# A two-layer trunk with a mixture of experts: VectorE computes every low half of a weight, GpSimd none

## The chip, the cores and the metric

One NeuronCore of one Trainium2 chip runs the kernel. The metric is the device time of one execution in microseconds, the median of three executions of the same program.

## The reference, cut to what matters

Two layers over 256 tokens of width 1024, everything in float32. Layer 0 ends in a dense SwiGLU, layer 1 in a top-2-of-8 mixture of experts.

```python
for i in range(DEPTH):                                  # 2
    hn = rmsnorm(h, norm_mix_g[i])
    proj = hn @ w_in[i]                                 # 1024 x 3584
    g_a, g_b = jnp.split(jax.nn.sigmoid(proj[..., c1:]), 2, axis=-1)
    y_a = conv_branch(u_conv, ...)                      # GLU, 31 taps, LayerNorm, silu, @ w_conv_pw
    y_b = ssm_branch(u_ssm, ...)                        # scan, gelu, @ w_ssm_glu
    h = h + (g_a * y_a + g_b * y_b) @ w_out[i]
    h = h + cross_attention(rmsnorm(h, norm_xattn_g[i]), mem_n, w_q[i], w_kv[i], w_o[i])
    hn = rmsnorm(h, norm_ffn_g[i])
    h = h + (swiglu if i % 2 == 0 else moe_swiglu)(hn, ...)   # experts: 8 x (1024 x 7168, 3584 x 1024)
return rmsnorm(h, final_norm_g)
```

## The kernel before

**Two halves of a weight.** A float32 product is made of three matmuls in the float32r format. A weight tile that has come from memory into `ring` is split in two: ScalarE copies it rounded into `w_hi` (the high half), and then VectorE or GpSimd subtracts, `w_lo = ring - w_hi` (the low half). TensorE multiplies high by high (line 726), low weight by high activation (727) and high weight by low activation (728). Most products with weights run so; the keys and values of the attention don't.

**The trunk** (both layers without the experts). `make_plan` (line 105) writes the order of all TensorE work out by hand and gives each weight chunk of 128x2048 a name for the engine of its low half, `"dve"` (VectorE) or `"pool"` (GpSimd). Of the 97 chunks that are split, GpSimd has 28: in each layer four of the gates (`gt`, the first chunk of each, done between the steps of the scan), two each of `za` and `ya`, two of `w_out`, two of `w_q` and two of `w_o`. `Splitter.to` makes the halves: ScalarE's at line 618, the low ones at line 621. Three chunks of `w_hi` and `w_lo` are in flight. Each engine has one instruction stream in order, and `split.upto(name)` (line 623) puts into it the splits of all chunks up to two beyond what `name` needs, ahead of that engine's wait for the result of `name`. So a low half of VectorE stands at a fixed place between its other work; GpSimd's stood in GpSimd's own stream. In the scan, which runs in eight steps a layer, VectorE does rotations, scans and 31x3 convolution taps (line 498), and GpSimd does sums and differences (2066, 2078, 2079, 2087, 2088) that VectorE and TensorE wait for. SyncE loads a chunk into a place of `ring` once the low half of the chunk three before is made.

**The expert loop.** All four engines and SyncE run a loop of eight equal rounds, one for each expert. A round takes 42 chunks of 1 MB, each loaded into one of seven places (`ring`, `memT`, `v`, two parts of `trigT`), in 84 halves of 128x1024 (`EH`). ScalarE rounds a half at line 639 and the low half is made at line 642; six halves of `w_hi` and `w_lo` are in flight. `ELOW` (line 215) names the engine of each: of every eight halves GpSimd had the last two, 20 of the 84, and VectorE 64. In the order of `LOOP` a round has ten `gu` tasks (gate and up, four halves and 24 matmuls each), the first `down` (16 halves of six matmuls), four `gu`, the second `down` (12 halves), and four small products that scatter the result into `h`. After a `gu` ScalarE applies silu (1353) and VectorE multiplies (1926); after every second one TensorE transposes (1064), ScalarE makes `a_hi` (1358) and VectorE `a_lo` (1934). The program takes a load of a chunk (line 582) only when the low half of the chunk seven before is made (`e_low_wait`). In its stream VectorE has, ahead of each product 1926, the low halves of the next four.

At the end of a round VectorE adds (1944, 1959), finishes, and begins the next with four small comparisons (1913, 1917) that choose the tokens. TensorE gathers the next expert's tokens at line 1010.

Of the kernel before, what the change touches and what calls it, by code (L numbers as in the profile page):

```python
# [27 lines left out]
P = 128  # L28
T = 256
TT = T // P  # L30
D = 1024
# [15 lines left out]
NE = 8  # L47
BLK = 512
# [10 lines left out]
C1 = C0 + G * GH  # L59
# [21 lines left out]
class Plan:  # L81
# [9 lines left out]
    def add(self, names, chunks=()):  # L91

        self.names += names
        for i, (src, split, low) in enumerate(chunks):
            if i < len(chunks) - 1:
                self.part += 1
                done = ("part", self.part)
            else:
                done = ("mm", self.first + len(self.names))
            self.chunks.append((src, split, low, done))  # L100
        for name in names:
            self.bound[name] = len(self.chunks)


def make_plan():
    plan = Plan()
    add = plan.add
    shared = ("dve", "pool")
    for l in range(L):
        for i in range(4):  # L110
            add([("hT", l, i)])
        for kind, n0 in (("cg", CW), ("ca", 0), ("us", C0)):
            for i in range(2):
                add([(kind, l, i)], [(("c", "w_in", l, n0 + 256 * i), True, "dve")])
        for kind in ("bd", "ct"):
            for r in range(2):
                add([(kind, l, r)])
        if l == 0:
            for i in range(4):
                add([("memT", i)])  # L120
        for p in range(PAIRS):
            for s in range(2):
                add([("bu", l, p, s)])
            kind, n = FILLERS[p]
            if kind == "k":
                for i in range(2):
                    add([("k", l, n, i)], [(("c", "w_kv", l, BLK * n + 256 * i), False, None)])
            elif kind == "v":
                add([("v", l, n, t) for t in range(TT)], [(("a", "w_kv", l, D + BLK * n, c), False, None) for c in range(2)])
            else:  # L130
                add([("gt", l, n, t) for t in range(TT)],
                    [(("a", "w_in", l, C1 + BLK * n, c), True, ("pool", "dve")[c]) for c in range(2)])
        add([("mean", l)])
        for n in range(2):
            for kind, n0, low in (("zg", D, "dve"), ("za", 0, "pool")):
                if n == 0 and kind == "za":
                    add([("var", l)])
                add([(kind, l, n, t) for t in range(TT)], [(("a", "w_ssm_glu", l, n0 + BLK * n, 0), True, low)])
            if n == 0:
                add([("rs", l)])  # L140
        for n in range(2):
            add([("ya", l, n, t) for t in range(TT)], [(("a", "w_conv_pw", l, BLK * n, 0), True, "pool")])
        for i in range(4):
            add([("mT", l, i)])
        for n in range(2):
            add([("out", l, n, t) for t in range(TT)],
                [(("a", "w_out", l, BLK * n, c), True, shared[c]) for c in range(2)])
        for i in range(4):
            add([("hT2", l, i)])
        for kind, h in ATTENTION:  # L150
            add([(kind, l, h)], [(("c", "w_q", l, HD * h), True, shared[h % 2])] if kind == "q" else ())
        for n in range(2):
            add([("o", l, n, t) for t in range(TT)], [(("a", "w_o", l, BLK * n, c), True, shared[c]) for c in range(2)])
        for i in range(4):
            add([("hT3", l, i)])
        if l == 0:
            for b in range(FBLK + 1):
                if b < FBLK:
                    add([("fgu", b, t) for t in range(TT)], [(("fgu", b, c), True, "dve") for c in range(2)])
                if b >= 1:  # L160
                    add([("fT", b - 1)])
                if b in FPIECE_END:
                    k = FPIECE_END.index(b)
                    lo = FPIECE_END[k - 1] if k else 0
                    add([("fdn", k, t, n) for t in range(TT) for n in range(2)],
                        [(("fdn", c), True, "dve") for c in range(lo, b)])
    add([("rt",)])
    add([("pos",)])
    loop = Plan(len(plan.names), plan.part)
    add = loop.add  # L170

    def gu(b):
        add([("gu", b)], [(("egu", b, c), True, None) for c in range(2) for _ in range(2)])

    def down(k):
        lo, hi = EPIECES[k]
        add([("edn", k, n) for n in range(2)], [(("edn", c), True, None) for c in range(lo, hi) for _ in range(2)])

    gu(0)
    for b in range(1, EBLK):  # L180
        gu(b)
        if b % 2 == 0:
            add([("eT", b // 2 - 1)])
        if b == EPIECES[0][1] + 1:
            down(0)
    add([("eT", EBLK // 2 - 1)])
    add([("gT",)])
    down(1)
    for t in range(TT):
        for n in range(2):  # L190
            add([("add", t, n)])
    return plan, loop
# [6 lines left out]
FPIECE_END = (4, 8, 11)  # L199
EPIECES = ((0, 8), (8, 14))  # L200
TRUNK, EXPERT = make_plan()
PLAN, LOOP = TRUNK.names, EXPERT.names
AT = {name: i for i, name in enumerate(PLAN)}
# [5 lines left out]
EH = len(ECHUNKS)  # L209
EC = EH // 2  # L210
HSLOTS = 2 * SPLITS
AHEAD_H = 4
assert EC % RAW_E == 0 and EH % HSLOTS == 0

ELOW = ["pool" if u // 2 % 4 == 3 else "dve" for u in range(EH)]
SPLIT_AT = [n for n, ch in enumerate(CHUNKS) if ch[1]]
LOW_COUNT = {}
for _who in ("dve", "pool"):
# [2 lines left out]
LOW_TOTAL = {who: sum(1 for n in SPLIT_AT if CHUNKS[n][2] == who) for who in ("dve", "pool")}  # L221
ELOW_PER = {who: ELOW.count(who) for who in ("dve", "pool")}
ELOW_COUNT = [ELOW[:u + 1].count(ELOW[u]) for u in range(EH)]

# [18 lines left out]
def trunk_kernel(nc, a, out):  # L243
    with ExitStack() as ctx:
        def sb(name, shape, dt=F32):
            return ctx.enter_context(nc.sbuf_tensor(name, shape, dt))

        def sem(name):
            return ctx.enter_context(nc.semaphore(name))
# [107 lines left out]
        over = sb("over", [P, 1], I32)  # L357
# [101 lines left out]
        over_ready = sem("over_ready")  # L459
# [138 lines left out]
        def e_low_wait(eng, it, u):  # L598
            who = ELOW[u % EH]
            n = LOW_TOTAL[who] + ELOW_COUNT[u % EH] - (ELOW_PER[who] if u < 0 else 0)  # L600
            eng.wait_ge(low_done[who], it * ELOW_PER[who] + n)

        class Splitter:
# [25 lines left out]
            def expert(self, it, u):  # L629
# [5 lines left out]
                if self.who == "hi":  # L635
# [3 lines left out]
                    self.eng.activation(hi, src, ACT.Copy).then_inc(hi_done, 1)  # L639
                elif ELOW[u] == self.who:  # L640
                    self.eng.wait_ge(hi_done, i2 * EH + (len(SPLIT_AT) + u + 1))
# [1341 lines left out]
        def _(pool):  # L1983
# [35 lines left out]
            split = Splitter(GP, "pool")  # L2019
# [20 lines left out]
            def h_rms():  # L2040
                for t in range(TT):
                    note(ssq_ready, 3 if t == 0 else 1)
                    link(GP.tensor_tensor(rstd[:, t:t + 1], ssq[:, t, 0:1], ssq[:, t, 1:2], ALU.add))
                    link(GP.tensor_scalar(rstd[:, t:t + 1], rstd[:, t:t + 1], 1.0 / D, RMS_EPS, ALU.mult, ALU.add))
                    GP.tensor_tensor(rstd[:, t:t + 1], rstd[:, t:t + 1], neg_half[:, 0:1], ALU.pow).then_inc(rstd_ready, 1)
# [7 lines left out]
            for l in range(L):  # L2053
# [20 lines left out]
                for p in range(PAIRS):  # L2074
                    kind, n = FILLERS[p]
# [39 lines left out]
            for t in range(TT):  # L2115
                GP.tensor_tensor(hn[:, t, :], hn[:, t, :], fgain, ALU.mult).then_inc(gained_ready, 1)

            def expert(it):
                for u in range(HSLOTS, EH + HSLOTS):
                    split.expert(it, u)  # L2120

            split.first_experts()
            pool.wait_ge(over_ready, 1)
            most = pool.value_load(over[0:1, 0:1], min_val=0, max_val=T)
            with pool.Fori(0, NE) as e:
                expert(e)
            with pool.If(most > P):
                with pool.Fori(0, NE) as e:
                    expert(e + NE)
            h_rms()  # L2130


# [22 lines left out]
```

## Time and profile before

| | before |
|---|---|
| median of three executions | 2105.66 us (2104.10 to 2106.63) |
| span of the profiled execution | 2103.4 us |
| TensorE busy | 1858.9 us (88%) |
| VectorE busy | 1699.1 us (81%) |
| ScalarE busy | 1117.0 us (53%) |
| GpSimd busy | 963.2 us (46%) |
| mean granted TensorE clock | 0.952 of full |

The span goes from the first to the last instruction of one profiled execution; the median stands 2.3 us above it. A busy time is the sum over an engine's instructions with their waiting inside them, so an instruction that has been started and held up by something is busy too. TensorE's ends are modelled, and its matmuls overlap: the distance from one start to the next is the better measure of its pace. The eight rounds of the expert loop follow each other at 135.2 us and make up 1081.6 us of the span; the trunk ahead of them takes about 1010 us.

### The profile page before, as it was taken

The page shows a single profiled execution, that of the slowest core. Times are in us where ns is not written, and L with a number is a line of the kernel's source. Part 1 is how long each engine was busy: PE and PEld are TensorE (multiplying, and loading weights), DVE is VectorE, ACT ScalarE, POOL GpSimd, SP SyncE. Part 2 cuts the span into 40 slices and gives each one's busy share as a digit, 9 for nine tenths or more (in the row PEclk, how much of TensorE's full clock was granted, in tenths as well). Part 3 has the DMA queues.
Part 4 walks back from the last instruction along what each step waited for, and adds up shares of the span by engine and source line. Part 5 has one row for each costly group of instructions (what it writes and reads, how often), then busy time and mean ns, then how long its engine had stood idle before and what let it go on. Part 6 is the DMA issues. An engine that isn't in the chain of part 4 may idle for free.

```text
span 2103.4 us, 27579 instructions
## 1 busy us (share of the span) xinstructions
PE 1858.9 (88%) x8555; PEld 1487.6 (71%) x8555; DVE 1699.1 (81%) x1830; ACT 1117.0 (53%) x1334; POOL 963.2 (46%) x838
## 2 busy tenths in 40 slices
PE   6768778999988887898999999999999999899996
PEld 6546557788876565687777777777777777677774
DVE  6799983455566998734898999989999899899997
ACT  4212234344342223343676776767767677677674
POOL 4855543299202545342443553534435345344442
PEclk9888889999999888998999999999999999999999
DMA  7223343346543323445798999999989999899994
GB/s 214 81 82 98 101 141 123 126 161 199 182 140 120 100 81 120 131 150 160 252 360 293 337 336 295 356 323 314 362 268 357 337 299 361 276 353 338 295 363 149
DMA packets 355167, 480.42 MB, mean 228 GB/s; under 512 B 11628, under 2 KB 295684, under 8 KB 355092
## 3 DMA queue, kind: packets, MB, share of 16 engines
q1 hardware_dynamic: 353536, 476.10, 67.5%
q0 software_dynamic: 736, 2.13, 0.4%
q10 hardware_dynamic: 820, 1.26, 0.2%
q8 instruction: 38, 0.62, 0.1%
q14 instruction: 37, 0.30, 0.0%
HBM read 478.40 MB, written 1.05 MB: 228 GB/s over the span
## 4 chain that ended last, share of the span: by engine, by line
DVE 38%; PE 33%; issue 18%; POOL 6%; ACT 3%; DVEq 1%; DMA 1%; ACTq 0%; POOLq 0%; SPq 0%
DVE w_lo L642 18%; PE ps L726 9%; PE ps L727 8%; PE ps L728 8%; DVE arena L498 3%; DVE w_lo L621 2%; DVE arena L1926 2%; DVE a_lo L1934 1%; DVE arena L1629 1%; PE ps L729 1%; PE ps L730 1%; PE ps L731 1%; POOL w_lo L621 1%; DVE h L1959 1%; DVE arena L1913 1%
## 5 line engine op out<-in xcount | busy, mean ns | idle before, releaser
L726 PE MATMUL ps<-w_hi,x_hi 128*128 128x512 f32 x1264 | 521.0, 412 | 106.3 <-DVE w_lo L621 43.5
L727 PE MATMUL ps<-w_lo,x_hi 128*128 128x512 f32 x1264 | 504.2, 399 | 0.0
L728 PE MATMUL ps<-w_hi,x_lo 128*128 128x512 f32 x1264 | 504.2, 399 | 0.0
L726 PEld LDWEIGHTS ps<-w_hi,x_hi 128*128 128x128 f32 x1264 | 245.5, 194 | 182.8 <-DVE w_lo L621 46.8
L642 DVE TENSOR_TENSOR w_lo<-ring,w_hi 128x1024 fp32r<-128x1024 f32 x230 | 332.7, 1500 | 11.1 <-DVE a_lo L1934 5.2
L639 ACT ACTIVATE w_hi<-ring 128x1024 fp32r<-128x1024 f32 x288 | 290.4, 1054 | 40.7 <-PE ps L728 38.0
L618 ACT ACTIVATE w_hi<-ring 128x2048 fp32r<-128x2048 f32 x97 | 185.5, 1914 | 215.5 <-PE ps L728 144.2
L726 PE MATMUL ps<-w_hi,a_hi 128*128 128x512 f32 x696 | 280.9, 404 | 19.7 <-DVE w_lo L642 12.2
L642 DVE TENSOR_TENSOR w_lo<-trigT,w_hi 128x1024 fp32r<-128x1024 f32 x160 | 277.8, 1783 | 7.1 <-DVE arena L1926 3.6
L642 POOL TENSOR_TENSOR w_lo<-ring,w_hi 128x1024 fp32r<-128x1024 f32 x64 | 201.7, 3172 | 177.5 <-ACT w_hi L639 177.5
L728 PEld LDWEIGHTS ps<-w_hi,x_lo 128*128 128x128 f32 x1264 | 244.4, 193 | 53.9
L727 PEld LDWEIGHTS ps<-w_lo,x_hi 128*128 128x128 f32 x1264 | 245.9, 195 | 49.4 <-issue 1.7
L727 PE MATMUL ps<-w_lo,a_hi 128*128 128x512 f32 x696 | 275.4, 396 | 0.0
L728 PE MATMUL ps<-w_hi,a_lo 128*128 128x512 f32 x696 | 274.8, 395 | 0.0
L621 DVE TENSOR_TENSOR w_lo<-ring,w_hi 128x2048 fp32r<-128x2048 f32 x69 | 168.5, 2442 | 88.3 <-ACT w_hi L618 86.0
L621 POOL TENSOR_TENSOR w_lo<-ring,w_hi 128x2048 fp32r<-128x2048 f32 x28 | 129.6, 4630 | 169.0 <-ACT w_hi L618 168.9
L639 ACT ACTIVATE w_hi<-trigT 128x1024 fp32r<-128x1024 f32 x192 | 194.1, 1054 | 23.3 <-PE ps L728 23.3
L726 PEld LDWEIGHTS ps<-w_hi,a_hi 128*128 128x128 f32 x696 | 133.4, 192 | 59.8 <-DVE w_lo L642 22.6
L642 POOL TENSOR_TENSOR w_lo<-memT,w_hi 128x1024 fp32r<-128x1024 f32 x32 | 79.2, 2494 | 197.9 <-ACT w_hi L639 197.9
L498 DVE SCALAR_TENSOR_TENSOR arena<-arena,taps 128x256 f32<-128x256 f32 x180 | 160.4, 933 | 3.3 <-DVE arena L1610 3.3
L642 POOL TENSOR_TENSOR w_lo<-v,w_hi 128x1024 fp32r<-128x1024 f32 x32 | 95.4, 3003 | 144.0 <-ACT w_hi L639 144.0
L728 PEld LDWEIGHTS ps<-w_hi,a_lo 128*128 128x128 f32 x696 | 133.2, 191 | 28.9
(276 smaller groups left out, 2957.0 us busy)
## 6 DMA issues: line engine op xcount, KB each, us to landing
ring<-in_moe_w_gate_up SPq DMA_DIRECT2D x214, 512.0 KB
trigT<-in_moe_w_gate_up SPq DMA_DIRECT2D x112, 512.0 KB
trigT<-in_moe_w_down SPq DMA_DIRECT2D x40, 1024.0 KB
ring<-in_moe_w_down SPq DMA_DIRECT2D x40, 1024.0 KB
memT<-in_moe_w_gate_up SPq DMA_DIRECT2D x64, 512.0 KB
v<-in_moe_w_gate_up SPq DMA_DIRECT2D x64, 512.0 KB
ring<-in_w_in SPq DMA_DIRECT2D x28, 1024.0 KB
ring<-in_ffn_w_gate_up SPq DMA_DIRECT2D x44, 512.0 KB
```

What stands on the lines that cost most here:

```text
L498: return E.scalar_tensor_tensor(conv[:, c, :], src, w, conv[:, c, :], ALU.mult, ALU.add)
L618: self.eng.activation(w_hi[:, m % SPLITS, :], ring[:, n % RAW, :], ACT.Copy).then_inc(hi_done, 1)
L621: self.eng.tensor_tensor(w_lo[:, m % SPLITS, :], ring[:, n % RAW, :], w_hi[:, m % SPLITS, :].bitcast(F32), ALU.subtract).then_inc(low_done ...
L639: self.eng.activation(hi, src, ACT.Copy).then_inc(hi_done, 1)
L642: self.eng.tensor_tensor(lo, src, hi.bitcast(F32), ALU.subtract).then_inc(low_done[self.who], 1)
L726: pe.matmul(o, hi, w_h, start=start, stop=False)
L727: pe.matmul(o, hi, w_l, start=False, stop=False)
L728: return pe.matmul(o, lo, w_h, start=False, stop=stop)
L729: pe.matmul(o, w_h, hi, start=start, stop=False)
L730: pe.matmul(o, w_h, lo, start=False, stop=False)
L731: return pe.matmul(o, w_l, hi, start=False, stop=stop)
L1926: V.tensor_tensor(h1[:, b % 4, :], sil[:, b % 4, :], o[:, 256:512], ALU.mult).then_inc(h1_ready, 1)
```

## The change

Every low half that was GpSimd's becomes VectorE's, in the trunk by the plan's names and in the experts by `ELOW`. GpSimd's expert loop, which did nothing else, is gone, with its waits and its read of `over`. GpSimd keeps its sums in the scan, its tables, the small steps of the norms, and its DMAs. VectorE's stream takes each new low half at the place where its own order (`upto`, `ahead`) puts it. Nothing else is moved, and the same arithmetic is done.

```diff
-    shared = ("dve", "pool")
+    shared = ("dve", "dve")
...
-                    [(("a", "w_in", l, C1 + BLK * n, c), True, ("pool", "dve")[c]) for c in range(2)])
+                    [(("a", "w_in", l, C1 + BLK * n, c), True, "dve") for c in range(2)])
...
-            for kind, n0, low in (("zg", D, "dve"), ("za", 0, "pool")):
+            for kind, n0, low in (("zg", D, "dve"), ("za", 0, "dve")):
...
-            add([("ya", l, n, t) for t in range(TT)], [(("a", "w_conv_pw", l, BLK * n, 0), True, "pool")])
+            add([("ya", l, n, t) for t in range(TT)], [(("a", "w_conv_pw", l, BLK * n, 0), True, "dve")])
...
-ELOW = ["pool" if u // 2 % 4 == 3 else "dve" for u in range(EH)]
+ELOW = ["dve"] * EH
...
-            def expert(it):
-                for u in range(HSLOTS, EH + HSLOTS):
-                    split.expert(it, u)
-
-            split.first_experts()
-            pool.wait_ge(over_ready, 1)
-            most = pool.value_load(over[0:1, 0:1], min_val=0, max_val=T)
-            with pool.Fori(0, NE) as e:
-                expert(e)
-            with pool.If(most > P):
-                with pool.Fori(0, NE) as e:
-                    expert(e + NE)
             h_rms()
```

## Rows read from the trace of the kernel before

**Rows 1.** Stages: us; PE, PEld, DVE, ACT, POOL busy (instructions); clock, DMA share, GB/s.
```profile
92.00:240.00 148.00, 108.71 (x426) 78.30 (x427) 137.19 (x233) 36.93 (x50) 83.85 (x58) 0.84 0.29 94
...
1227.60:1362.80 135.20, 127.95 (x576) 102.16 (x575) 124.39 (x99) 96.56 (x112) 59.77 (x20) 1.00 0.96 326
...
1903.60:2038.80 135.20, 127.94 (x576) 102.17 (x575) 124.40 (x99) 96.59 (x112) 59.80 (x20) 1.00 0.96 326
```

**Rows 2.** Timeline of VectorE in one pair of gu tasks: start, us, instruction [idle before].
```profile
1316.39 0.41 DVE L1926 TENSOR_TENSOR arena<-arena,ps 128x256 f32<-128x256 f32 x1
1317.03 4.57 DVE L642 TENSOR_TENSOR w_lo<-ring,w_hi 128x1024 fp32r<-128x1024 f32 x2 [0.23 <-DVE arena L1926]
1321.51 0.41 DVE L1926 TENSOR_TENSOR arena<-arena,ps 128x256 f32<-128x256 f32 x1
1322.23 0.69 DVE L1934 TENSOR_TENSOR a_lo<-ps,a_hi 128x512 fp32r<-128x512 f32 x1 [0.31 <-DVE arena L1926]
1323.14 2.94 DVE L642 TENSOR_TENSOR w_lo<-ring,w_hi 128x1024 fp32r<-128x1024 f32 x2 [0.22 <-DVE a_lo L1934]
1326.00 2.35 DVE L642 TENSOR_TENSOR w_lo<-memT,w_hi 128x1024 fp32r<-128x1024 f32 x2
1328.27 0.41 DVE L1926 TENSOR_TENSOR arena<-arena,ps 128x256 f32<-128x256 f32 x1
```

**Rows 3.** Timeline of GpSimd, the same pair and the start of the round.
```profile
1280.80 4.77 POOL L642 TENSOR_TENSOR w_lo<-memT,w_hi 128x1024 fp32r<-128x1024 f32 x2 [18.29 <-ACT w_hi L639]
...
1317.52 6.34 POOL L642 TENSOR_TENSOR w_lo<-ring,w_hi 128x1024 fp32r<-128x1024 f32 x2 [5.54 <-ACT w_hi L639]
```

**Rows 4.** Timeline of VectorE at the start of the round.
```profile
1280.25 0.34 DVE L1913 TENSOR_SCALAR arena<-arena 128x128 f32<-128x128 f32 x1
1280.78 2.50 DVE L1913 TENSOR_SCALAR arena<-arena 128x128 f32<-128x128 f32 x1 [0.19 <-DVE arena L1913]
```

**Rows 5.** Timeline of TensorE in the same round: pace, and the waits in front of instructions.
```profile
1251.78 0.66 PE L1064 MATMUL ps<-ident,arena 128*128 128x128 f32 x4 [0.91 <-DVE arena L1926]
...
1273.18 3.70 PE L1097 MATMUL ps<-arena 128*128 128x512 f32 x8 [1.26 <-DVE arena L1944]
1276.32 0.79 PE L726 MATMUL ps<-w_hi,x_hi 128*128 128x512 f32 x1
...
1337.74 0.39 PE L726 MATMUL ps<-w_hi,a_hi 128*128 128x512 f32 x1
...
1344.31 0.39 PE L728 MATMUL ps<-w_hi,a_lo 128*128 128x512 f32 x1
1345.41 0.50 PE L726 MATMUL ps<-w_hi,a_hi 128*128 128x512 f32 x1 [0.71 <-DVE w_lo L642]
```

**Rows 6.** Groups by line in the same round: busy, mean ns | idle before, what ended it.
```profile
L642 DVE TENSOR_TENSOR w_lo<-ring,w_hi 128x1024 fp32r<-128x1024 f32 x29 | 41.6, 1485 | 1.3 <-DVE a_lo L1934 0.7 <-DVE arena L1926 0.5 <-DVE h L1959 0.2
L639 ACT ACTIVATE w_hi<-ring 128x1024 fp32r<-128x1024 f32 x37 | 37.4, 1054 | 5.7 <-PE ps L728 5.0 <-ACT arena L1363 0.6
```

**Rows 7.** Stages of 5.2 us with loads of down and of gate and up (columns as Rows 1).
```profile
1232.80:1238.00 5.20, 5.20 (x25) 4.29 (x24) 4.98 (x4) 4.12 (x6) 2.22 (x1) 1.00 1.04 406
1310.80:1316.00 5.20, 5.20 (x24) 4.30 (x24) 4.98 (x5) 4.11 (x6) 1.18 (x1) 1.00 1.10 349
```

**Rows 8.** Timeline of VectorE in layer 0 of the trunk: scan steps and LayerNorm.
```profile
115.51 4.99 DVE L498 SCALAR_TENSOR_TENSOR arena<-arena,taps 128x256 f32<-128x256 f32 x5 [0.24 <-DVE arena L1610]
...
133.86 9.18 DVE L498 SCALAR_TENSOR_TENSOR arena<-arena,taps 128x256 f32<-128x256 f32 x5 [0.24 <-DVE arena L1610]
...
252.03 2.29 DVE L621 TENSOR_TENSOR w_lo<-ring,w_hi 128x2048 fp32r<-128x2048 f32 x1
...
271.27 12.96 DVE L1699 TENSOR_SCALAR arena<-ident,arena 128x128 f32<-128x128 f32 x2 [0.98 <-POOL arena L2094]
```

**Rows 9.** Timeline of GpSimd in the same stretches of layer 0.
```profile
138.08 4.68 POOL L621 TENSOR_TENSOR w_lo<-ring,w_hi 128x2048 fp32r<-128x2048 f32 x1
...
275.14 9.01 POOL L621 TENSOR_TENSOR w_lo<-ring,w_hi 128x2048 fp32r<-128x2048 f32 x2
```

## The prediction, made before the changed kernel was run

> **What bounds the kernel now.** I read the times by stage first. The round of the expert loop is the unit that counts: it lasts 135.20 us, is the same to a few hundredths from one to the next, and there are eight, so half of the kernel is one number times eight. In it TensorE is shown busy for 127.95 us and VectorE for 124.39 us; ScalarE has 96.56 us and GpSimd only 59.77 us in 20 instructions [rows 1]. Nobody is idle enough to be called a bystander but ScalarE and GpSimd. Then I read the timelines of that round side by side, because a busy share can't tell work from being held.
>
> The reader should see this in them. VectorE's low half of 128x1024 has two durations. Two in a row take 2.35 us, which is a step of 1.14 us each (2.27 us from the start of these two to the product behind them); another two take 4.57 us [rows 2]. The long ones lie where GpSimd makes its own low halves: 6.34 us for two of them, from 1317.52 us on, over VectorE's 4.57 us and the start of its 2.94 us [rows 2, 3]. It isn't special to that instruction: of two equal comparisons of 128x128 at the start of the round one takes 0.34 us, and the other, begun together with a low half of GpSimd, 2.50 us; there GpSimd itself needs 4.77 us for two, about 2.4 us each [rows 3, 4]. So a low half on GpSimd stops VectorE for about as long as GpSimd runs alone, some 2.3 us, while VectorE would have made the same half in 1.14 us. The products that read PSUM (0.41 and 0.69 us) have one duration everywhere and aren't stopped.
>
> The Trainium skill says the same of the mechanism ("Trainium Architecture — The Big Picture", section "What this means for kernel authors"): VectorE and GpSimd share a pair of ports to SBUF and hold them exclusively, not in shares. The 0.34 and 2.50 us of [rows 4] agree.
>
> TensorE is not at its own pace either. Undisturbed, 29 steps from 1337.74 to 1344.31 us make 0.2266 us for a matmul, and then the next waits for a low half: 1345.41 instead of 1344.54 us [rows 5]. The clock is granted in full in the whole loop [rows 1].
>
> **The change in the expert loop.** It removes 20 instructions of GpSimd a round and adds 20 low halves to VectorE. The wait of each (for `w_hi`) is one that ScalarE has met long before, and the load that waits for a low half waits for the same event from another engine. What remains is three demands on a round:
>
> *VectorE.* In a pair of `gu` tasks, from product to product, 11.88 us pass (1316.39 to 1328.27), with six low halves and two of GpSimd beside them [rows 2]. The first two take 4.57 instead of 2.35 us, the next two 2.94 instead of 2.35 us: 2.81 us of being held. Take these away and add two halves at 1.14 us: 11.88 - 2.81 + 2.28 = 11.35 us. For the whole round: ten pairs of GpSimd's halves save 2.8 us and cost 2.28 us each, and the held comparisons give back another 2.2 to 4 us [rows 4]; of 135.20 us VectorE is idle for 10.8 us [rows 1], part of it unavoidable steps of 0.2 to 0.3 us between dependent instructions. The demand is at most 124.39 - 28 - 3 + 22.8 + 10.8 = 127.0 us.
>
> *TensorE.* A round has 504 large matmuls: 504 x 0.2266 = 114.2 us. Seven groups of transposes cost 0.45 us each from the last matmul before to the regular pace after, 3.2 us; two gathers of 16 matmuls 1.8 us each, 3.6 us; the scatter and its change of format, 1273.18 to 1276.32 us and 0.4 us behind it, 3.5 us; the small transpose 0.2 us. Together 124.7 us. Two waits on short chains, 0.91 and 1.26 us with some 0.2 us of latency each [rows 5], make 127.2 us. The rest to 135.2 us, 8.0 us, are about a dozen waits for low halves, of which the 0.71 us of [rows 5] is one. Both short chains begin with VectorE being late with low halves that are stretched today, so up to 1 us of them goes as well. In a pair of `gu` tasks TensorE needs 48 x 0.2266 + 0.45 = 11.33 us, against VectorE's 11.35 us: a tie. I add back 0.6 us of waits for that.
>
> *Loads.* A chunk is 1.049 MB. With loads of gate and up the queues run at 349 GB/s, with those of down at 406 GB/s, both with the DMA engines full [rows 7]. A round has 28 and 14 of them: 29.4 / 0.349 + 14.7 / 0.406 = 84.1 + 36.2 = 120.3 us. In the long run of `gu` tasks a pair needs 4.19 / 0.349 = 12.0 us of loads in 11.35 us; that deficit of 0.65 us over five pairs, 3.3 us, is covered by the seven places: six of them filled are 6 x 2.84 us = 17 us of work ahead (a chunk is a quarter of a pair's 11.35 us).
>
> So the round goes to 127.2 - 1.0 + 0.6 = 126.8 us, set by TensorE with VectorE right behind. Bounds: 125 us (TensorE with no wait) and 131 us (halfway back, if the tie costs 0.5 us at every `gu`). The loop gains 8 x 8.4 = 67 us, between 34 and 82 us.
>
> **The change in the trunk.** Twenty-eight chunks move. GpSimd holds VectorE for about 4.6 us with each, VectorE makes one in 2.29 us [rows 8, 9].
>
> *The scan*, four chunks a layer. VectorE is the bound there: busy 137.19 of 148 us [rows 1]. Five taps take 4.99 us without and 9.18 us with a low half of GpSimd over them [rows 8, 9]: 4.2 us less, 2.2 us more for the half itself, 2.0 us for each of eight, 16 us. The half now stands right before the rotations, together with the one VectorE had already, so TensorE begins the gates' product later than with GpSimd's early half and ends it later as well, by about 4 us as I read the timeline. What is queued behind it on TensorE is the product of the step before, for which GpSimd waits one step later; by the timeline it comes just in time. If not, up to 4 us each in eight places, which would eat the gain: bounds of this term +10 us of loss and 18 us of gain.
>
> *LayerNorm and the two products around it.* In layer 0 two comparisons of line 1699 last 12.96 us: GpSimd issues four DMAs (until 275.14 us) and then makes two chunks in 9.01 us [rows 8, 9]. The chunks gone, VectorE is free at 275 us instead of 284 us, but TensorE goes on only behind `za`, which ends near 277 us: 7.5 us. The rest of the chain gives and takes: `y_lo` is held 4.6 us less and has 2.2 us more ahead of it, a product of `ya` now has its low half in line, three held instructions become short. I take 9 us for layer 0. In layer 1, where no DMAs stand ahead, I take 5 us.
>
> *`w_out`, `w_q`, `w_o`*, twelve chunks. They fall into VectorE's long waits for TensorE, and GpSimd's were early enough; only the small steps of two norms waited for GpSimd. I take 3 us in all, between -3 and +6 us.
>
> The trunk: 16 + 9 + 5 + 3 = 33 us of gain, between 12 and 42 us. The dense layer has no chunk that moves.
>
> **Sum.** Against the profile's own 2103.4 us: 67 + 33 = 100 us, 2003 us. The median stands 2.3 us above: 2005.7 us, and I say 2005 us.
>
> **Rivals.**
>
> *The loads become the bound.* For it: they are at a share of 0.96 already [rows 1], and the deficit in the `gu` stretch is real. Against it: they were late nowhere in the loop, ScalarE's idle time before a high half ends with TensorE [rows 6]. If places run out, a round would take what the loads need plus the stretches in which they stand still today, 120.3 + 10 = 130 us: 42 us from the loop, 30 us from the trunk, 2034 us. The Trainium skill ("DMA: Bandwidth & Descriptors", section "Where 436 GB/s comes from") puts the memory side of a core at about 358 GB/s. By it an estimate for the 44.0 MB of a round is 123 us, above the 120.3 us from rows; but 406 GB/s is in the trace, so the measurement decides.
>
> *VectorE ties and loses in the loop.* Its demand was bounded at 127 us, and each time that it is late TensorE waits with all that follows, as now. At 0.4 us for each of fourteen `gu` tasks a round is 132 us: 26 us from the loop, 25 us from the trunk, 2055 us.
>
> *Slower: the stretched low halves aren't GpSimd's doing.* The mean of a group is 1.49 us for 29 of them [rows 6], and over the round some 1.63 us. If DMA writes or ScalarE's reads stretched them, 20 more at 1.63 us come on top of a VectorE that is full: 124.39 + 10.8 + 32.6 = 167.8 us a round and some 260 us more in the loop, 2365 us. It would decide from 0.54 us a half on, what VectorE's 10.8 idle us can take. Against it speaks that the durations are of two kinds, not smeared, and [rows 4].
>
> *The change doesn't do what it says*: VectorE's stream would have to stop at a load that waits for it. That GpSimd ran ahead in its stream isn't needed by anybody; I see no such circle. One in a hundred.
>
> **How the numbers follow.** Forecast (2005 us, with its own range 1985 to 2025 us): 0.70. Loads: 0.12. Tie lost: 0.13. Slower: 0.04; no change, 0.01. The range of 8 in 10 takes the likeliest case and the loads, with their ends: 1985 to 2042 us. Faster by over 0.2% (about 4 us, what a measurement of this kernel can tell from no change) is 0.95, within it 0.01, slower 0.04.
>
> **What would show it.** A round of 126 to 128 us in the times by stage; the 84 low halves of VectorE in it with one duration, near 1.2 us, and the comparisons of line 1913 at 0.34 us; VectorE busy for 115 to 118 us; TensorE's waits for low halves below 1 us a round. DMA at 347 GB/s on the mean. In the trunk: taps of 5 us everywhere, line 1699 at 4 us in layer 0. The prediction is wrong if ScalarE waits for loads in the loop, or if low halves stay long with GpSimd silent.

## The result, and the profile after

| | kernel before | changed kernel |
|---|---|---|
| median of 3 runs, us | 2105.66 (2104.10 to 2106.63) | 2050.34 (2049.28 to 2051.73) |
| ratio | | 0.9738, 95% interval 0.9723 to 0.9754 |
| span of the profiled execution, us | 2103.4 | 2047.5 |
| first and last of the 32 additions to `h`, us | 1139.1, 2088.3 | 1097.1, 2032.8 |
| one round of the expert loop, us | 135.2 | 133.3 |

The kernel is faster by 55 us, not by 100 us. The additions of line 1959 close each round of the expert loop, four in 2.7 us, so their first and last place divide the gain: seven rounds take (2032.8 - 1097.1 - 2.7) / 7 = 133.3 us each, and by the first addition the changed kernel is 42.0 us ahead. So what lies ahead of the loop, together with the first round, gave 42 us, and the seven rounds behind it, 1.9 us each, gave 13 us. The first of the two is good to a few us only: in five executions that differ from the changed kernel by increments at the start of VectorE's stream alone, the first addition stands between 1095.8 and 1101.8 us. A round repeats better: 133.3 us here, 132.8 us with the loop shifted by 128 (below).

The times by stage of one round show who fills it (us; busy time of TensorE, its weight loads, VectorE, ScalarE, GpSimd with instructions; clock, DMA share, GB/s), to be read beside [rows 1]:

```profile
1182.30:1315.60 133.30, 128.02 (x575) 104.52 (x574) 114.31 (x118) 96.09 (x112) 0.00 (x0) 0.97 0.97 331
```

GpSimd is silent, and VectorE is busy for 114.3 instead of 124.4 us although it makes 20 more low halves. The groups by line of the same round show why; they answer to [rows 6], where the mean was 1485 ns:

```profile
L642 DVE TENSOR_TENSOR w_lo<-ring,w_hi 128x1024 fp32r<-128x1024 f32 x36 | 42.2, 1221 | 4.4 <-ACT w_hi L639 3.6 <-DVE h L1959 0.2 <-DVE a_lo L1934 0.2
L642 DVE TENSOR_TENSOR w_lo<-trigT,w_hi 128x1024 fp32r<-128x1024 f32 x24 | 28.3, 1221 | 1.4 <-ACT w_hi L639 0.7 <-DVE arena L1926 0.2
```

All 84 low halves last 1.22 us. The holding is gone as forecast, and yet the round isn't at 126.8 us. One number in the row of the stage is new: the clock is 0.97, where it was 1.00. TensorE's waits for low halves in a round were eight before (us in total, times, longest):

```profile
PE ps L726 <- DVE w_lo L642: 5.1, 8, 1.7
```

After, they are a single long one, beside two short ones on other chains:

```profile
PE ps L726 <- DVE w_lo L642: 4.5, 1, 4.5
PE ps L1097 <- DVE arena L1944: 0.6, 1, 0.6
PE ps L1064 <- DVE arena L1926: 0.2, 1, 0.2
```

The timeline of VectorE at a round's start names its source (start, us, instruction [idle before]). It stands where [rows 4] stood:

```profile
1234.48 2.36 DVE L642 TENSOR_TENSOR w_lo<-ring,w_hi 128x1024 fp32r<-128x1024 f32 x2 [0.22 <-DVE h L1959]
1239.21 0.34 DVE L1913 TENSOR_SCALAR arena<-arena 128x128 f32<-128x128 f32 x1 [2.37 <-issue]
1239.75 0.35 DVE L1913 TENSOR_SCALAR arena<-arena 128x128 f32<-128x128 f32 x1 [0.19 <-DVE arena L1913]
1243.64 0.35 DVE L1917 TENSOR_SCALAR arena<-arena 128x128 f32<-128x128 f32 x1 [3.54 <-issue]
...
1244.76 2.36 DVE L642 TENSOR_TENSOR w_lo<-memT,w_hi 128x1024 fp32r<-128x1024 f32 x2 [0.24 <-DVE arena L1917]
```

The comparisons themselves are short now, 0.34 us. But VectorE stands still twice, for 2.37 and 3.54 us, with "issue" as the reason: it waits for no engine and no transfer that the profile shows. Over the kernel this occurs seven times, once at each return to the top of the loop and not at the first entry:

```profile
DVE arena L1917 <- issue: 25.0, 7, 3.9
...
DVE arena L1913 <- issue: 15.8, 7, 2.6
```

And the table of DMA queues (packets, MB, share) has one row that changed. Before:

```profile
q14 instruction: 37, 0.30, 0.0%
```

After:

```profile
q14 instruction: 72, 0.59, 0.1%
```

That is 35 packets more, five for each of seven returns. What the standstill does to TensorE is in its timeline, after the change:

```profile
1241.20 0.39 PE L728 MATMUL ps<-w_hi,x_lo 128*128 128x512 f32 x1
1246.04 0.79 PE L726 MATMUL ps<-w_hi,x_hi 128*128 128x512 f32 x1 [4.45 <-DVE w_lo L642]
1246.63 0.63 PE L727 MATMUL ps<-w_lo,x_hi 128*128 128x512 f32 x1
1247.06 0.63 PE L728 MATMUL ps<-w_hi,x_lo 128*128 128x512 f32 x1
...
1251.69 0.39 PE L727 MATMUL ps<-w_lo,x_hi 128*128 128x512 f32 x1
1251.91 0.39 PE L728 MATMUL ps<-w_hi,x_lo 128*128 128x512 f32 x1
```

The stretch behind the wait, in the times by stage:

```profile
1246.04:1251.30 5.26, 5.26 (x12) 4.12 (x13) 5.04 (x6) 0.00 (x0) 0.00 (x0) 0.50 0.57 177
```

TensorE begins 4.61 us late (1246.04 against 1241.20 + 0.23). Then the step from one matmul to the next is 0.43 us instead of 0.227 us: the granted clock is 0.50 there, the lower of the two levels (1.2 GHz). Thirteen steps in 5.65 us instead of 2.95 us are 2.7 us more. Together that is 7.3 us a round.

### The profile page after: what moved, and what is told of

It is laid out like the page before. It is cut to its first block, busy times and chain, and to the rows that moved or that the text cites. A ratio compares the mean times of both kernels' runs of the same rounds, so it can differ in the third digit from the quotient of the medians.

```text
span 2047.5 us, 27558 instructions
## 1 busy us (share of the span) xinstructions
PE 1835.6 (90%) x8555; PEld 1493.0 (73%) x8555; DVE 1618.5 (79%) x2018; ACT 1114.2 (54%) x1334; POOL 373.7 (18%) x650
## 3 DMA queue, kind: packets, MB, share of 16 engines
q10 hardware_dynamic: 820, 1.26, 0.2%
## 4 chain that ended last, share of the span: by engine, by line
PE 55%; DVE 27%; issue 11%; ACT 2%; POOL 2%; DMA 1%; DVEq 1%; ACTq 0%; POOLq 0%; SPq 0%
PE ps L726 16%; PE ps L727 15%; PE ps L728 15%; DVE w_lo L642 9%; DVE arena L498 3%; DVE w_lo L621 3%; PE ps L729 1%; PE ps L730 1%; PE ps L731 1%; DVE arena L1629 1%; DVE h L1959 1%; DVE arena L1610 1%; PE ps L1064 1%; DVE a_lo L1934 1%; PE ps L795 1%
## 5 line engine op out<-in xcount | busy, mean ns | idle before, releaser
L726 PE MATMUL ps<-w_hi,x_hi 128*128 128x512 f32 x1264 | 519.1, 411 | 116.2 <-DVE w_lo L621 81.6
L642 DVE TENSOR_TENSOR w_lo<-ring,w_hi 128x1024 fp32r<-128x1024 f32 x294 | 346.9, 1228 | 35.5 <-ACT w_hi L639 28.7
L621 DVE TENSOR_TENSOR w_lo<-ring,w_hi 128x2048 fp32r<-128x2048 f32 x97 | 238.9, 2473 | 118.7 <-ACT w_hi L618 116.3
L726 PE MATMUL ps<-w_hi,a_hi 128*128 128x512 f32 x696 | 273.9, 394 | 3.3 <-DVE w_lo L621 3.3
L2043 POOL TENSOR_TENSOR rstd<-ssq 128x1 f32<-128x1 f32 x14 | 4.1, 291 | 1405.7 <-ACT hn L1151 1401.5
L642 DVE TENSOR_TENSOR w_lo<-trigT,w_hi 128x1024 fp32r<-128x1024 f32 x192 | 226.5, 1221 | 10.6 <-ACT w_hi L639 5.1
L727 PEld LDWEIGHTS ps<-w_lo,a_hi 128*128 128x128 f32 x696 | 131.2, 188 | 26.7
L498 DVE SCALAR_TENSOR_TENSOR arena<-arena,taps 128x256 f32<-128x256 f32 x180 | 133.0, 781 | 3.3 <-DVE arena L1610 3.3
L1353 ACT ACTIVATE arena<-ps 128x256 f32<-128x256 f32 x112 | 43.0, 384 | 163.0 <-PE ps L728 162.9
L642 DVE TENSOR_TENSOR w_lo<-memT,w_hi 128x1024 fp32r<-128x1024 f32 x96 | 113.2, 1220 | 7.3 <-ACT w_hi L639 5.0
```

The costliest lines, as they stand in the source:

```text
L498: return E.scalar_tensor_tensor(conv[:, c, :], src, w, conv[:, c, :], ALU.mult, ALU.add)
L621: self.eng.tensor_tensor(w_lo[:, m % SPLITS, :], ring[:, n % RAW, :], w_hi[:, m % SPLITS, :].bitcast(F32), ALU.subtract).then_inc(low_done ...
L642: self.eng.tensor_tensor(lo, src, hi.bitcast(F32), ALU.subtract).then_inc(low_done[self.who], 1)
L726: pe.matmul(o, hi, w_h, start=start, stop=False)
L727: pe.matmul(o, hi, w_l, start=False, stop=False)
L1353: nc.scalar.activation(sil[:, b % 4, :], o[:, 0:256], ACT.Silu).then_inc(sil_ready, 1)
```

## The experiments

The theory with which I began, called F in the expectations: VectorE's loop has become longer in instructions, 292 in the program as built instead of 252 (20 subtracts and 20 steps of the register from which a wait takes its value), so that its top is no longer held when it jumps back, and must be fetched again. The rivals: the length alone decides, wherever the loop stands (L); GpSimd's absence or the new order causes the stall (G); the round is bound at 133 us by something else, and the stall only shows that VectorE has time (B). Where a ratio or a range stands below, the number is the median of four or five executions; where none stands, it is of one. Executions of one kernel lie 2 to 5 us apart, and those of the kernel before had their median at 2105.1 to 2105.6 us each time.

### Shifting the loop by 128 and by 64 instructions

Against the changed kernel, 128 instructions that do nothing for anybody, at the very start of VectorE's stream:

```diff
             V.memset(half_pi[:, :], math.pi / 2)
+            for _ in range(128):
+                V.sem_inc(filler, 1)
             normalise(h, hn, rstd, rstd_ready, hn_ready)
```

> The changed kernel with 128 increments of a semaphore that nobody reads put on VectorE at 1.7 us of the span, where it idles 10.9 us for the first norm. No work in the rounds changes; only the place of VectorE's loop in its instruction stream moves by 128. Theory F (fetching: at each of the 7 returns to the top of VectorE's loop, instructions that were dropped are fetched again, and whether they were dropped depends on the loop's place as well as on its length, 292 instructions against 252 before): the two stalls of 2.4 and 3.5 us put down to issue at a round's start vanish, queue q14 goes from 72 packets back to about 37, TensorE's wait of 4.5 us and its 0.43 us matmul steps behind it vanish, a round falls from 133.3 to 126 to 127 us, the whole to 1996 to 2003 us. The Trainium skill (Runtime: NRT & Kernel Launch, Instruction fetch mechanics) gives blocks of 256 instructions and two of them held; by that a loop of 292 is held whole unless it begins in the last 36 places of a block, and a shift of 128 takes it out of them. Rival L (length alone: a loop of over 256 is always fetched again): no change, 133.3 us a round, 2047 to 2052 us. Rival B (the round is bound by something else at 133 us, and the stall only shows it): the stall may go, the round stays over 131 us.

Measured: 2048.46 us (ratio to before 0.9729, 0.9712 to 0.9745), 73 packets, and the stalls as they were. Taken alone this would have spoken for L or B. The second kernel has 64 in place of 128:

> The same with 64 increments instead of 128. Theory F: as with 128, since a shift of 64 also takes a start out of the last 36 places of a block of 256: 1996 to 2003 us, no stall. If the unit is smaller than 256 (the packets of q14 are of 8 KB, which would be 128 instructions), one of the two shifts may be as slow as the changed kernel and the other not. Rival L: 2047 to 2052 us with both.

Measured: 1997.2 us, 38 packets, not one stall of VectorE in the loop. It is the changed kernel with 64 useless instructions more, and it is 53 us faster. L is out, since the length is the same, and B is out, since the round is now 125.7 us ((1980.6 - 1097.8 - 2.7) / 7). F stands, but not with blocks of 256: with such blocks the shift of 128 would have cleared the loop as well. That one unit of 128 changes nothing and half of one changes everything points to units of 128.

### The kernel before, with a loop as long as that of the changed one

```diff
                     self.eng.tensor_tensor(lo, src, hi.bitcast(F32), ALU.subtract).then_inc(low_done[self.who], 1)
+                elif self.who == "dve" and not isinstance(it, int):
+                    for _ in range(2):
+                        self.eng.sem_inc(filler, 1)
...
+            for _ in range(28):
+                V.sem_inc(filler, 1)
```

> The kernel before, GpSimd still with its 20 low halves a round, but VectorE's loop made as long as that of the changed kernel: two increments of an unread semaphore in each place where the changed kernel has one more subtract with its register step (40 a round), and 28 of them ahead of the loop, so that it also begins at the same place. Theory F: the stalls of about 2.4 and 3.5 us at the round's start and the extra 35 packets of q14 appear although GpSimd still splits; a round goes from 135.2 to 139 to 143 us, the whole to 2130 to 2160 us. Rival G (the stall comes of GpSimd's absence or of the changed order of the low halves, not of the code): no stall, a round within 1 us of 135.2, 2104 to 2112 us.

Measured: 2121.27 us, 73 packets, and the stalls in the timeline of VectorE, here at the first two returns:

```profile
1148.60 0.35 DVE L1919 TENSOR_SCALAR arena<-arena 128x128 f32<-128x128 f32 x1 [2.67 <-issue]
1149.14 2.15 DVE L1919 TENSOR_SCALAR arena<-arena 128x128 f32<-128x128 f32 x1 [0.20 <-DVE arena L1919]
1152.64 0.35 DVE L1923 TENSOR_SCALAR arena<-arena 128x128 f32<-128x128 f32 x1 [1.35 <-issue]
...
1281.25 2.36 DVE L643 TENSOR_TENSOR w_lo<-ring,w_hi 128x1024 fp32r<-128x1024 f32 x2 [0.22 <-DVE h L1965]
...
1290.86 0.35 DVE L1923 TENSOR_SCALAR arena<-arena 128x128 f32<-128x128 f32 x1 [0.18 <-DVE arena L1923]
```

The same place in the kernel before, around the two comparisons of [rows 4]:

```profile
1277.97 2.36 DVE L642 TENSOR_TENSOR w_lo<-ring,w_hi 128x1024 fp32r<-128x1024 f32 x2 [0.22 <-DVE h L1959]
...
1283.58 2.07 DVE L1917 TENSOR_SCALAR arena<-arena 128x128 f32<-128x128 f32 x1 [0.30 <-DVE arena L1913]
1285.84 0.35 DVE L1917 TENSOR_SCALAR arena<-arena 128x128 f32<-128x128 f32 x1 [0.19 <-DVE arena L1917]
```

The cause is shown with all of GpSimd's work in place: G is out. The size was below what I expected, 137.4 us a round ((2104.5 - 1139.9 - 2.7) / 7) and not 139 to 143. The kernel before loses time at this place anyway, because GpSimd holds two of the comparisons there, 2.50 us [rows 4] and 2.07 us. From the end of the low halves to the end of the fourth comparison, 5.9 us pass in it (1280.25 to 1286.19) and 7.7 us here, at the same return (1283.52 to 1291.21): part of the standstill takes the place of being held.

### The trunk's part alone

All trunk chunks on VectorE, the loop with GpSimd's 20 halves as before. (GpSimd's count starts at 20, since no trunk chunk adds to it now.)

> Only the trunk's part of the change: all trunk low halves on VectorE, the expert loop as in the kernel before (GpSimd 20 of 84 low halves; its count of low halves starts at 20 by one increment, since no trunk half counts there now). The prediction's trunk term is -33 us (12 to 42); the two traces put the beginning of the second round's additions 42.0 us earlier, of which some 3 belong to the first round and its lead-in. Expected: 2062 to 2073 us, first addition at 1099 to 1106 us, rounds of 135.2 us, VectorE's loop of 252 instructions with no stall at its top, q14 37 to 39 packets. If the whole gain of the changed kernel were in the trunk and the loop gave nothing, it would be 2050.

Measured: 2071.32 us (ratio 0.9834, 0.9818 to 0.9851); rounds of 135.2 us, 36 packets, no stall; first addition at 1104.9 us against 1139.1 us. So the trunk gives 34.2 us by the medians too, and of the 42.0 us of the changed kernel the first round, which has no return ahead of it, gives the other 7.8 us (7.0 us in the run further down that has the loop's part alone).

### Two more shifts, for the size of a unit

Five packets at a return and the slow shifts 0 and 128 led to a theory with numbers, U: four units of 128 instructions are held, one of which is the next one; a loop that touches three units keeps its top, one that touches four loses it. With 292 instructions four are touched only from the last 35 places of a unit.

> The changed kernel with 36 unread increments ahead of the loop. Theory U, formed from shifts 0 (72 packets), 128 (73), 64 (38) and from the 5 extra packets of 8 KB, so 128 instructions each, at a return: VectorE holds 4 units of 128 instructions, one of them being the next one; a loop that touches 4 units loses its top, one that touches 3 keeps it. A loop of 292 touches 4 only if it begins in the last 35 places of a unit (93 to 127), so a shift of 36 must put it clear: 1995 to 2000 us, q14 37 or 38 packets, a round of 125.7 us. Rival W (some other dependence on the place, as a slow stretch of half of every 128): the shift of 36 may still be slow, 2046 to 2052 us.

> The same with 92 increments, the last shift that theory U still holds clear for every starting place that it allows: 1995 to 2000 us, q14 38 packets. Rival W: slow again before 128 is reached, 2046 to 2052 us.

Measured: 2000.42 us with 36 and 1995.13 us with 92, 37 packets both. So 36, 64 and 92 are clear, 0 and 128 are not. For an unknown starting place U calls all shifts from 36 to 92 safe; its two ends and its middle are. The edges of the slow stretch, 35 places wide by U, weren't looked for, so its width is not shown.

### Fewer instructions by joining low halves

```diff
+                elif c % 14 and not isinstance(it, int):
+                    if k == 1:
+                        m = u % HSLOTS // 2
+                        self.eng.wait_ge(hi_done, i2 * EH + (len(SPLIT_AT) + u + 1))
+                        self.eng.tensor_tensor(w_lo[:, m, :], raw_e[c % RAW_E][:, :], w_hi[:, m, :].bitcast(F32),
+                                               ALU.subtract).then_inc(low_done[self.who], 2)
                 elif ELOW[u] == self.who:
```

> No shift. VectorE's two low halves of a chunk become one subtract of 128x2048 that waits for the second high half, for 39 of the 42 chunks of a round: 253 instructions in the loop instead of 292, and the loop begins where that of the changed kernel begins. Theory U: 253 instructions touch at most 3 units from any place that the shifts allow (127 + 253 is 380, under 384), so no stall and 37 or 38 packets. The subtract takes about twice 1.22 us less one fixed part, 2.2 to 2.4 us, and the first low half of a chunk comes later by about one high half and one low half (1.1 + 1.2 us). If TensorE has that much lead, 1995 to 2002 us; if not, waits for low halves of up to 1 us per chunk appear, and a round goes up to 130 us, 2030 us in all. Rival L2 (the length counts, but the stall has nothing to do with held units): cannot say. Rival B: over 2040.

Measured: 2012.57 us (ratio 0.9560, 0.9544 to 0.9576), 36 packets, no stall at the return. The loop begins where that of the changed kernel begins; 39 instructions fewer in it are enough. So the shift itself isn't needed, and length and place both count. Its subtracts:

```profile
L644 DVE TENSOR_TENSOR w_lo<-ring,w_hi 128x2048 fp32r<-128x2048 f32 x15 | 34.1, 2288 | 5.8 <-ACT w_hi L639 5.5 <-DVE h L1965 0.3
```

The round is (1999.2 - 1103.9 - 2.7) / 7 = 127.5 us, 1.8 us longer than with single halves at full speed. TensorE shows 1.2 us of waits in it, for VectorE's joined halves and for the short chains, against 0.4 us; where the rest is stays open.

### A standstill of the same length, from ordinary work

Against the shift of 64, three reduces whose results nobody reads, around the first comparisons:

```diff
+                V.tensor_reduce(smx[:, 0, 0:1], h[:, :, :].rearrange("p t n -> p (t n)"), AX_X, ALU.max)
                 for t in range(TT):
                     llink(V.tensor_scalar(pickg[:, t, :], iota, slot[:, t, one(it)], gate[:, t, one(it)],
...
+                for j in range(2):
+                    V.tensor_reduce(smx[:, 1, j:j + 1], h[:, :, :].rearrange("p t n -> p (t n)")[:, 0:1600], AX_X, ALU.max)
                 for t in range(TT):
                     llink(V.tensor_scalar(pick[:, t, :], iota, slot[:, t, one(it + 1)], mask[:, t, one(it + 1)],
```

> The kernel with the shift of 64 (1997.2 us, no fetch at a return), with a standstill of the same length put in by ordinary work: one reduce over 128x2048 ahead of the first pick of a round and two over 128x1600 ahead of the next, all unread, together 5.4 to 6 us by the 692 ns of the 128x512 reduce in the trunk. It asks whether the 7.6 us a round between the two positions of the loop are the price of any such standstill of VectorE (TensorE's wait of 4.5 us and then its slow clock), or whether fetching costs beside it. Theory S (any standstill): TensorE waits about 4.5 us for low halves at the round's start and then makes matmul steps of 0.43 us for about 5 us, a round of 132 to 134 us, 2042 to 2055 us, 38 packets. Rival E (fetching costs by itself, as by the traffic of its packets): a round of 129 to 131 us, TensorE at full clock after the wait, 2020 to 2035 us.

Measured: 2049.97 us, 38 packets, a round of 133.1 us. The reduces take the place of the fetching in VectorE's timeline:

```profile
1237.75 2.28 DVE L1915 TENSOR_REDUCE smx<-h 128x1 f32<-128x2048 f32 x1
...
1240.98 3.54 DVE L1921 TENSOR_REDUCE smx<-h 128x1 f32<-128x1600 f32 x2 [0.15 <-DVE arena L1917]
```

and TensorE answers as it did to the fetching:

```profile
1246.83 0.80 PE L727 MATMUL ps<-w_hi,x_hi 128*128 128x512 f32 x1 [4.43 <-DVE w_lo L643]
1247.42 0.63 PE L728 MATMUL ps<-w_lo,x_hi 128*128 128x512 f32 x1
1247.85 0.63 PE L729 MATMUL ps<-w_hi,x_lo 128*128 128x512 f32 x1
```

So the price of a return is the price of 5.8 us in which VectorE makes no low half: 4.4 us of wait in TensorE, then matmuls at half the clock. The packets cost nothing beside that, to 0.2 us a round (133.1 against 133.3 us).

### The loop's part alone, and the best version

The kernel before with all 84 low halves of a round on VectorE, and with 92 increments ahead, which put its loop at the place of the shift of 64:

```diff
-ELOW = ["pool" if u // 2 % 4 == 3 else "dve" for u in range(EH)]
+ELOW = ["dve"] * EH
...
+            for _ in range(92):
+                V.sem_inc(filler, 1)
```

> Only the expert loop's part of the change: the trunk splits as before, VectorE makes all 84 low halves of a round, and 92 unread increments stand ahead of the loop, so that it begins at the same place as with the shift of 64 (the stream ahead of it is 28 shorter). The prediction's loop term was -67 us (34 to 82). Rounds of 135.2 and 125.7 us make 9.5 us a round, 76 us for eight: 2027 to 2033 us, first addition at 1130 to 1134 us (before 1139.1, one round of the eight lies ahead of it), no stall, 37 packets. If the two parts don't add up (the trunk's term was -34.2 us alone, both together with the shift -107.9), it would be off by more than 4 us.

Measured: 2031.34 us (ratio 0.9651, 0.9636 to 0.9666), 74.2 us below the kernel before, 37 packets, rounds of 125.7 us. With the trunk's 34.2 us that makes 108.4 us.

> The kernel of the shift of 64 again, with an interval: the version that beats both. Expected 1995 to 2000 us, a ratio to the kernel before of 0.947 to 0.950, the same profile as in the look.

Measured: 1997.62 us (1996.36 to 2001.15), ratio 0.9486 (0.9473 to 0.9499), 107.9 us below the kernel before. The two parts add up, and this version beats both kernels. A round of it, in the times by stage:

```profile
1230.25:1355.95 125.70, 125.25 (x576) 102.75 (x575) 113.51 (x118) 96.23 (x111) 0.00 (x0) 1.00 1.03 350
```

TensorE is busy for all but 0.45 us of it, at full clock. These are all the waits that it has there:

```profile
PE ps L1065 <- DVE arena L1929: 0.2, 1, 0.2
PE ps L1098 <- DVE arena L1947: 0.2, 1, 0.2
```

## Why the prediction was wrong, step by step

The direction was right, and the time was not: 2050.3 us lies above the range, which ended at 2042 us.

**The step that failed** is the one for VectorE in the loop: "The demand is at most 124.39 - 28 - 3 + 22.8 + 10.8 = 127.0 us", and with it "What remains is three demands on a round". It was a sum of durations of instructions and of idle time seen before. The busy part came out: 116.2 us in the sum, 114.3 us in the trace. The idle part, carried over as 10.8 us, was 19.0 us (133.3 - 114.3). The 40 places that the change adds to VectorE's loop had no price, since the trace of before shows none: there the first comparison follows the low halves without a gap [rows 4]. The fourth demand, fetching the top of the loop again, went from nothing to 5.9 us of standstill a return. That the loop's length and place bring it about is shown by the shifts and the shorter loop; that it does so by touching a fourth unit of 128 is theory U, which fits all runs and which none of them tests at its edge. Seven returns at 7.6 us (133.3 - 125.7) are 53 us, and 2050.3 - 53 = 1997 us, which is what the shift measured. I had named two ways of missing, the loads and a lost tie, and the time fell next to the second (2055 us); but that is luck, and it isn't that one. VectorE ties and loses nothing: where it isn't made to fetch, no low half is late. Neither of the two signs that I had named for being wrong appeared: ScalarE waits for no load in the round, and the low halves are short.

**The upper bound** of a round doesn't follow from its own words. 0.5 us at each of fourteen `gu` tasks are 7 us, and on top of the 126.2 us without the tie that is 133 us, not 131 us. A bound worked out so would all but have reached the 133.3 us measured, and for a reason that didn't occur.

**TensorE's 126.8 us a round** was 1.1 us too long. Without the fetching it is 125.7 us. The sum of its work, 124.7 us, stands; what the prediction took for about a dozen waits for low halves, 8.0 us, is eight in the trace of before, 5.1 us of waiting with a slow restart behind each; the two short chains, which I left at most of their 0.91 and 1.26 us [rows 5], wait for 0.2 us each, and the 0.6 us for the tie weren't needed.

**The loop's 67 us** would have been 74.2 us, as the loop's part alone shows. In the changed kernel it is some 21 us: 7.8 us from the first round and 13 us from the seven others, and with the trunk's 34.2 us that is the 55 us measured.

**VectorE's durations** came as forecast: one duration of 1.22 us, comparisons of 0.34 us. Its busy time was somewhat overrated, 115 to 118 us against 114.3 us measured.

**The loads** are no bound: in the clear version they run at 350 GB/s over the whole round, where 347 was forecast, and no engine waits for them. The rival of 2034 us is out.

**The trunk's 33 us** are 34.2 us in the run that has it alone. By places, as the start of the same instruction in the two traces: the last product of line 1656 in a layer's scan, the third of the four products of line 1690 (`glu`), the norm at the head of layer 1, the first addition to `h` in the loop. Each column is one execution, so differences of 1 or 2 us say little.

| us | before | trunk alone | ahead by | gained in this stretch | forecast |
|---|---|---|---|---|---|
| scan, layer 0 | 251.31 | 243.85 | 7.5 | 7.5 | 8 |
| LayerNorm, layer 0 | 300.63 | 283.53 | 17.1 | 9.6 | 9 |
| rest of layer 0 | 611.68 | 590.00 | 21.7 | 4.6 | most of 3 |
| scan, layer 1 | 824.02 | 795.27 | 28.8 | 7.1 | 8 |
| LayerNorm, layer 1 | 868.10 | 834.05 | 34.1 | 5.3 | 5 |
| from there to the first addition | 1139.1 | 1104.9 | 34.2 | 0.1 | rest of 3 |

The taps and the two comparisons of line 1699 in layer 0 show the mechanism, to be read beside [rows 8]:

```profile
112.76 5.00 DVE L498 SCALAR_TENSOR_TENSOR arena<-arena,taps 128x256 f32<-128x256 f32 x5 [0.24 <-DVE arena L1610]
131.13 4.92 DVE L498 SCALAR_TENSOR_TENSOR arena<-arena,taps 128x256 f32<-128x256 f32 x5 [0.24 <-DVE arena L1610]
...
262.22 1.20 DVE L1699 TENSOR_SCALAR arena<-ident,arena 128x128 f32<-128x128 f32 x2 [0.98 <-POOL arena L2094]
```

Line 1699 takes 1.20 us instead of 12.96 us; I had left 4 us for it.

## What to carry to other kernels

A runtime loop has a length in instructions on each engine, and a change that only adds work to an engine can lengthen it past what the engine holds, as it did here between 252 and 292 on VectorE. Count the instructions of the loop before and after, register steps and waits included, and look at the top of the loop for idle time put down to issue and at the packets of the instruction queues, before anything else is blamed. If they show it, try a shift of the loop or a shorter loop first: here 64 instructions that do nothing were worth 53 us. A standstill of another engine costs TensorE the wait and then the clock, here 4.6 and 2.7 us.

## What the runs showed of the hardware

- VectorE's loop of 292 instructions is fetched again at every return from shifts 0 and 128 and never from 36, 64 and 92; with 253 instructions at the place of shift 0 it isn't either. A return that fetches costs five packets of 8 KB (0.30 MB in 37 packets) and, in the changed kernel, 5.8 us of standstill in two pieces (25.0 + 15.8 us in seven returns). The Trainium skill ("Runtime: NRT & Kernel Launch", section "Instruction fetch mechanics") tells of this: an engine other than TensorE holds 512 instructions in blocks of 256, and a jump to one that isn't held waits for a fetch. The total fits the runs (four units of 128), and so does the stall; the blocks of 256 don't, since a loop of 292 would then be slow from 35 of 256 places (the expectation of the shift by 128 says 36) and the shifts 0 and 128 couldn't both be slow. The measurement decides. That one of the four units is the next one ahead is worked out from the five packets and the shifts, and isn't shown by itself.
- That a packet is 128 instructions has a second, rough support: the streams of VectorE, ScalarE, GpSimd and SyncE before have 1956 + 1153 + 868 + 671 = 4648 instructions as built, 36.3 times 128, and the queue moved 37 packets. The sum counts a second expert loop that isn't entered here, and two executions of the shift of 64 moved 38 and 37 packets, so the count is good to about one.
- TensorE's clock went to the lower level behind a wait of 4.45 us and was back 5.65 us later where the wait came of fetching, and 5.60 us later, behind 4.43 us, where it came of three reduces. In the trace of before, with waits of at most 1.7 us for low halves in a round, it stays at 1.00 [rows 1]. In the kernel before with the longer loop it fell too in a round, behind a wait of 2.69 us.
